# One instruction per head, not one per key tile, in the softplus of a stick-breaking attention

**Profile.** How to read it: one execution, slowest core, us unless ns; L and a number is a source line. 1 busy time by engine, 2 the same in 40 slices (tenths; PEclk the granted TensorE clock), 3 DMA queues, 4 the chain that set the end, 5 groups by cost and what they waited for, 6 DMA issues and landing times.

```text
span 2603.0 us, 27187 instructions
## 1 busy us (share of the span) xinstructions
PE 2437.2 (94%) x10416; PEld 1355.0 (52%) x10416; DVE 1097.9 (42%) x1815; ACT 533.5 (20%) x1066; POOL 238.2 (9%) x185
## 2 busy tenths in 40 slices
PE   7999799997999999988899799989899889999997
PEld 3444447743444444444874487655485444444443
DVE  2234744554333333345542554457355533333333
ACT  1121301112111111133221322065001111111112
POOL 0004300001000000002531353000000100000000
PEclk9999999998999999999999899989999999999998
DMA  5210204113999999830001000102131359999994
GB/s 218 97 65 32 85 29 162 65 65 154 424 411 417 416 419 417 372 130 33 1 33 65 33 1 33 65 1 113 59 135 36 126 240 418 417 413 416 415 420 203
DMA packets 35712, 498.14 MB, mean 191 GB/s; under 512 B 3888, under 2 KB 3888, under 8 KB 5808
## 3 DMA queue, kind: packets, MB, share of 16 engines
q1 hardware_dynamic: 34944, 494.40, 46.2%
q0 software_dynamic: 688, 2.62, 0.3%
HBM read 494.91 MB, written 2.10 MB: 191 GB/s over the span
## 4 chain that ended last, share of the span: by engine, by line
PE 88%; DVE 6%; ACT 3%; issue 2%; POOL 1%; DMA 0%; DVEq 0%; ACTq 0%; POOLq 0%
PE bank L1191 17%; PE bank L406 9%; PE bank L1210 9%; PE bank L1734 6%; PE bank L2293 6%; PE bank L627 6%; PE bank L1137 5%; PE bank L2377 5%; PE bank L2303 3%; PE bank L1225 2%; PE bank L1226 2%; PE bank L765 2%; PE bank L520 2%; PE bank L1786 2%; PE bank L1151 1%
## 5 line engine op out<-in xcount | busy, mean ns | idle before, releaser
L1191 PE MATMUL bank<-weights,arena 128*64 128x512 f32 x2048 | 445.0, 592 | 1.6 <-DVE arena L1238 1.6
L1191 PEld LDWEIGHTS bank<-weights,arena 128*64 128x64 f32 x2048 | 146.1, 137 | 294.1 <-issue 292.0
L1210 PE MATMUL bank<-weights,arena 128*64 128x512 f32 x1024 | 233.4, 598 | 0.0
L406 PE MATMUL bank<-weights,arena 128*128 128x512 f32 x480 | 208.3, 594 | 3.6 <-DVE arena L2075 1.5
L1257 DVE TENSOR_TENSOR h<-h,bank 128x512 f32<-128x512 f32 x256 | 174.7, 687 | 62.3 <-PE bank L1226 58.2
L1246 DVE TENSOR_TENSOR arena<-arena,bank 128x512 f32<-128x512 f32 x32 | 22.0, 688 | 375.2 <-PE bank L1191 375.2
L2293 PE MATMUL bank<-arena,weights 128*128 128x512 f32 x384 | 168.6, 593 | 0.0
L1734 PE MATMUL bank<-arena,weights 128*128 128x512 f32 x384 | 167.2, 593 | 1.3 <-DVE arena L346 1.3
L406 PEld LDWEIGHTS bank<-weights,arena 128*128 128x128 f32 x480 | 91.1, 191 | 118.0 <-issue 115.3
L1210 PEld LDWEIGHTS bank<-weights,arena 128*64 128x64 f32 x1024 | 67.8, 136 | 127.2 <-issue 127.2
L1734 PEld LDWEIGHTS bank<-arena,weights 128*128 128x128 f32 x384 | 71.9, 190 | 88.0 <-issue 86.5
(11 more groups left out here) (428 smaller groups left out, 3343.2 us busy)
## 6 DMA issues: line engine op xcount, KB each, us to landing
weights<-in_moe_w_gate SPq DMA_DIRECT2D x64, 2048.0 KB, 11.5
weights<-in_moe_w_up SPq DMA_DIRECT2D x64, 2048.0 KB, 15.3
weights<-in_moe_w_down SPq DMA_DIRECT2D x64, 2048.0 KB, 10.9
weights<-in_od_w_in SPq DMA_DIRECT2D x11, 2048.0 KB, 8.0
weights<-in_ev_w_in SPq DMA_DIRECT2D x8, 2048.0 KB, 18.3
weights<-in_xa_wk SPq DMA_DIRECT2D x4, 2048.0 KB, 9.7
weights<-in_xa_wq SPq DMA_DIRECT2D x4, 2048.0 KB, 12.0
weights<-in_xa_wv SPq DMA_DIRECT2D x4, 2048.0 KB, 15.3
```

Source lines behind the costliest of these rows:

```text
L406: mm = pe.matmul(bank, left[:, j, a * P:(a + 1) * P], right(j), start=j == 0, stop=j == self.half - 1)
L1191: mm = pe.matmul(bank[e * CAP:(e + 1) * CAP, :], self.xsT[:, c, e * CAP:(e + 1) * CAP], wt[:, c, :], start=c == 0, stop=c == KD - 1)
L1210: mm = pe.matmul(k.banks[4 + n][e * CAP:(e + 1) * CAP, :], self.hT[:, m, e * CAP:(e + 1) * CAP], wt[:, m, n * 512:(n + 1) * 512], start=m ...
```

**Starting point.**

| | before |
|---|---|
| median of 3 runs | 2602.69 us (2602.61 to 2603.43) |
| profiled execution: time, span | 2605.21 us, 2603.0 us |
| TensorE, VectorE, ScalarE, GpSimd busy | 94%, 42%, 20%, 9% of the span |
| 1735 to 1770 us: TensorE, VectorE, ScalarE busy | 32.81, 24.01, 31.23 of 35 us |
| granted TensorE clock, 1716.6 to 1726.4 us | 0.71 |
| granted TensorE clock, 1735 to 1770 us | 0.90 |

**Computes.**

```python
def stick_breaking_mixer(q, k, v):
    ...
    def block(args):
        qb, blk = args
        logits = jnp.einsum('bhqd,bhkd->bhqk', qb, k).astype(jnp.float32) * scale
        q_pos = blk * SB_BLOCK + jnp.arange(SB_BLOCK)
        earlier = k_pos[None, :] < q_pos[:, None]
        log_keep = jnp.where(earlier, jax.nn.log_sigmoid(-logits), 0.0)
        log_between = lax.cumsum(log_keep, axis=3, reverse=True) - log_keep
        log_w = jnp.where(earlier, jax.nn.log_sigmoid(logits) + log_between, -jnp.inf)
        return jnp.einsum('bhqk,bhkd->bhqd', jnp.exp(log_w).astype(v.dtype), v)
```

**Patch.** The size, the exponential, the logarithm and the softplus of a head become one instruction each over all 1280 columns. The copies of the logits stay four, and so do the four masks, which now follow the one softplus. The semaphores count heads where they counted tiles: ScalarE waits for the one size, VectorE for the one logarithm. The size waits for the last of the four copies.

```diff
--- before.py
+++ after.py
@@ -2611,14 +2611,11 @@
                 act.wait_ge(k.A.full, full)
                 act.activation(self.span(lgs[hh % 3], kt), bank[:, 0:self.width(kt)], ACT.Copy,
                                scale=SBD ** -0.5).then_inc(k.A.free, 1)
-            for j, kt in enumerate(reversed(range(NT))):
-                act.wait_ge(self.sa, 4 * hh + j + 1)
-                sp = self.span(sps[hh % 2], kt)
-                act.activation(sp, sp, ACT.Exp, scale=-1.0).then_inc(self.se, 1)
-            for j, kt in enumerate(reversed(range(NT))):
-                act.wait_ge(self.se, 8 * hh + j + 1)
-                sp = self.span(sps[hh % 2], kt)
-                act.activation(sp, sp, ACT.Ln, bias=1.0).then_inc(self.se, 1)
+            sp = sps[hh % 2]
+            act.wait_ge(self.sa, hh + 1)
+            act.activation(sp, sp, ACT.Exp, scale=-1.0).then_inc(self.se, 1)
+            act.wait_ge(self.se, 2 * hh + 1)
+            act.activation(sp, sp, ACT.Ln, bias=1.0).then_inc(self.se, 1)
 
         softplus(0)
         for hh in range(SBH):
@@ -2803,18 +2800,16 @@
 
         def sizes(hh):
 
-            for j, kt in enumerate(reversed(range(NT))):
-
-                dve.wait_ge(k.A.free, k.A.stored(a0 + 4 * hh + max(hh - 2, 0) + j + 1))
-                sp, lt = self.span(sps[hh % 2], kt), self.span(lgs[hh % 3], kt)
-                dve.scalar_tensor_tensor(sp, lt, -1.0, lt, ALU.mult, ALU.max).then_inc(self.sa, 1)
+            sp, lt = sps[hh % 2], lgs[hh % 3]
+            dve.wait_ge(k.A.free, k.A.stored(a0 + 4 * hh + max(hh - 2, 0) + NT))
+            dve.scalar_tensor_tensor(sp, lt, -1.0, lt, ALU.mult, ALU.max).then_inc(self.sa, 1)
 
         def softplus(hh):
 
-            for j, kt in enumerate(reversed(range(NT))):
-                dve.wait_ge(self.se, 8 * hh + 4 + j + 1)
-                sp, lt = self.span(sps[hh % 2], kt), self.span(lgs[hh % 3], kt)
-                link(dve.scalar_tensor_tensor(sp, lt, 0.0, sp, ALU.max, ALU.add))
+            dve.wait_ge(self.se, 2 * hh + 2)
+            link(dve.scalar_tensor_tensor(sps[hh % 2], lgs[hh % 3], 0.0, sps[hh % 2], ALU.max, ALU.add))
+            for kt in reversed(range(NT)):
+                sp = self.span(sps[hh % 2], kt)
                 dve.tensor_tensor(sp[:, 0:P], sp[:, 0:P], mask, ALU.mult).then_inc(self.ssp, 1)
 
         dve.wait_ge(k.R.free, k.R.stored(k.R.emptied))
```

**Forecast.** In the stick-breaking stage TensorE and ScalarE were taken as tied, with ScalarE's loop setting the period in about four heads. Start 2.0 us plus 4 x 1.0 us, about 6 us slower, gave 2608.8 us, range 2604.8 to 2613.5.

**Effect.** Change in run time: +0.25%.

| | before | changed |
|---|---|---|
| median | 2602.69 us (2600.51 to 2603.55, 12 runs) | 2608.26 us (2607.18 to 2609.93, 12 runs) |
| ratio, 95% interval | | 1.0025 (1.0017 to 1.0033) |
| profiled execution: time, span | 2605.21, 2603.0 us | 2607.94, 2606.1 us |
| first logits to the end of the stick-breaking stretch | 86.37 us | 90.69 us |
| ScalarE busy in that stretch | 75.26 us | 70.97 us |

The kernel got slower by 5.57 us, against a forecast of 6.1. ScalarE works 4.3 us less in the stretch, and the stretch is 4.32 us longer.

A forecast was written before the change was run, and what follows sets the result against it.

The forecast's parts named there:

- The price per head: ScalarE loop, stick-breaking stage: 1.49 us wait for the single size, less 0.18 and 0.30 saved; about 1.0 us in four heads.
- That ScalarE has no slack: Stick-breaking stage: ScalarE, busy 31.23 of 35 us on the chain of waits, has at most about a microsecond spare per head.
- the rival in which TensorE sets the pace and the wait vanishes: Stick-breaking stage: ScalarE's wait falls into idle time, only 0.5 us per head saved shows, 2599 us; no separate chance given.
- The start: First head: first sums wait for whole size, logarithm and softplus, less 0.3 us from the exponential; about 2.0 us added.
- The granted clock: High-side risk: longer idle stretches could lower TensorE's granted clock again, 0.71 in the first head; no time or chance given.

**Why the prediction was right, and which step failed.**

The main cause of the 5.57 us is that ScalarE now waits for one size over all 1280 columns. Before, the four sizes were made while ScalarE still copied logits or took the first exponentials, and in the later heads it started these without a pause; after, it stands for about 1.56 us in every head from the third on. Each head is one turn of a loop: ScalarE copies the last logits, takes exponentials, logarithms and weights and stores the values, and the store lets TensorE make the next last logits. This loop sets the pace for half of the heads, so its turn is what counts. One turn, from last logits copy to last logits copy:

| kernel | wait for the size | exponential, logarithm | turn | device time |
|---|---|---|---|---|
| before | 0 | four each | 9.52 us (19.03 over two turns) | 2602.69 us |
| changed | 1.56 us | one each | 10.56 us | 2608.26 us |
| size alone as one instruction | 1.56 us | four each | 11.25 us | 2611.09 us |
| changed, but four sizes | 0.76 us | one each | 9.76 us | 2604.33 us |

The last two kernels were timed beside runs of the kernel before with a median of 2603.38 us. So with the four sizes put back, and the rest of the change kept, 0.95 us of loss are left.

The turns differ as the waits and the merged instructions do: 0.80 us between the last row and the changed kernel is the wait, 0.69 us between the third and the changed kernel is chiefly what a single exponential and a single logarithm save (1.55 against 1.27 us each, 0.56 together).

- **The price per head** was forecast as 1.49 us of wait less 0.5 us saved by fewer instructions, 1.0 us, in about four heads. It measured 1.04 us per turn (10.56 less 9.52), and on TensorE four distances between one head's sums over later keys and the next's grew by 1.39, 1.12, 1.12 and 1.20 us, 4.83 in all where 4.0 were forecast. This step held, a little small.
- **That ScalarE has no slack** held. In the rival in which TensorE sets the pace and the wait vanishes, TensorE would not have waited longer. It did: its waits for ScalarE's store of the values grew from one of 2.3 us to three of 3.9 us together, as the waits list shows.
- **The start failed.** A term of 2.0 us was carried to the end in full, on the ground that the first sums over later keys need the whole logarithm and the whole softplus of the first head. These sums did start 2.20 us later, counted from the first logits, and the chain of waits does run through them: VectorE subtracts them, then makes the softplus of the second head and the size of the third, for which ScalarE waits. But when TensorE next waited for ScalarE, for the last logits ahead of the third head's sums, 0.57 us were left (28.67 us after the first logits, then 29.24). The first sums ended only 0.98 us later, since they ran in 6.27 us where they took 7.49: in both traces the granted clock was 0.50 (1.2 GHz) from 9 to 13 us after the first logits and 1.00 (2.4 GHz) from 14 us on, so the later sums did less of their work at 0.50. From the subtraction to the size of the third head VectorE then took 3.83 us where it had taken 4.41, and the single logarithm saved 0.28 us; the wait for that whole size took a part of this away again.

  After that came luck: the last logits took 1.12 us where they took 2.07, at a higher clock, and by the third head's sums the changed kernel was 0.38 us ahead. Two runs agree that little of the delay is left. With logarithm and softplus alone merged, the first sums were as late, the same last logits started 28.78 us after the first, and the kernel took 2601.11 us, beside 2603.38 us before. With the first head alone put back to tiles, the first sums were on time, those last logits came 0.44 us earlier than in the changed kernel, and the stick-breaking stretch, from the first logits to the next part, took 90.52 us against 90.69; the median of the whole was 2611.64 us, with three times near 2607 us and five near 2612 us, where 2606.3 us was expected.
- **The granted clock** was named as a risk. It did fall in later pauses (the sums of the fifth head took 5.97 us after a pause of 1.12, those of the sixth 4.60), but in the traces the mean of the stick-breaking stretch is 0.92 before and after, and TensorE's busy time in it is even 0.62 us less after the change. In the timed runs the mean clock of a whole execution averages 0.970 in the 12 runs of the changed kernel and in 24 of the kernel before. So it is not what sets the two apart.

So the total of 6.1 us came out near the measured 5.57 in part by luck: of the 2.0 us of the start 0.57 were left, which the clock more than took back, while the four turns cost 4.83 us and not 4.0. In the traces the stretch grew by 4.32 us, which the four turns cover (4.83, less 0.38 and 0.13 won earlier). The remaining 1.25 us of the timed difference are not traced to a cause. The traces do not show executions at the median: that of the kernel before, 2605.21 us, was 2.5 us above its median, and the times of this kernel ranged over 3.0 us.

The Trainium skill, page "Perfetto Trace Analysis", section "Optimizing Scalar/DVE Operations", says both halves of this: grouping work into larger operations can raise throughput where the engine is saturated, and breaking instructions up may let work finish sooner where ScalarE or VectorE are not saturated but leave bubbles on other engines. The traces agree: before, ScalarE worked 75.26 of the stretch's 86.37 us, and merging its logarithm and VectorE's softplus cost nothing (2601.11 us, beside 2603.38); VectorE worked 56.92 us of it, and merging its size alone left ScalarE standing and cost 7.7 us.

**What to carry to other kernels.**

Before merging instructions per tile into one, look at what the first of them overlaps with: a merged producer starts after its last input, and its consumer after its last output. Here 0.56 us per head were won by fewer instructions and 1.56 us of overlap between two engines lost. Merge where producer and consumer already wait for the whole, and keep tiles where one engine feeds another on the loop that sets the pace. And follow a late result down the chain of waits before its delay is put into a sum: here 2.20 us at the first sums were 0.57 us by the time TensorE next waited for ScalarE.

**What the runs showed of the hardware that was not expected.**

TensorE's clock after a short pause is not the same each time. Before, with a pause of 2.29 us for ScalarE's store up to 1737.05 us, the granted clock was 0.50 (1.2 GHz) from 1736.00 to 1742.80 us. With the first head by tile, a pause of 2.22 us at the same place left it at 1.00 (2.4 GHz) in the 6.6 us that followed, and a pause of 1.25 us in the next head was followed by a lower one (0.64 from 1746.50 to 1751.00 us). In the changed kernel one pause of 1.12 us was followed by 0.58 (1759.00 to 1763.00 us), another of the same length by 1.00 (1779.00 to 1786.00 us). The times of one kernel can lie in groups that go with the mean clock: near 2607 us at 0.970 and near 2612 us at 0.967 with the first head by tile, near 2611 us at 0.971 and near 2616 us at 0.967 with the size alone merged. In which stretch the slower executions lose it was not traced.

Switching ScalarE from exponential to logarithm costs one table load of 1.28 us and hardly more here: in the changed kernel the exponential ends at 1773.79 us, the load runs from 1773.81, and the logarithm starts at 1775.10. The Trainium skill, page "ScalarE: Activation LUTs", section "What ACT_TABLE_LOAD costs", gives about 1283 ns for the load, and a drain of about 1380 ns on top. The trace agrees on the load (1283 ns) but not on the drain: from the exponential's end to the logarithm's start it has 1.31 us in all.
